# Pairs of state-space groups, moved vector work and a shared norm buffer in a two-block transformer kernel

**Profile.** One profiled execution on the slowest core, in us unless ns is written; L12 is line 12 of the kernel. 1 busy time (PEld: TensorE's weight loads), 2 busy tenths in 40 slices (PEclk: granted clock), 3 DMA queues, 4 the chain that ended last, 5 costly groups with the idle time before them and its releaser, 6 DMA issues. The chain is left out here.

```text
span 2387.7 us, 43594 instructions
## 1 busy us (share of the span) xinstructions
PE 2311.2 (97%) x19759; PEld 1714.8 (72%) x19759; DVE 588.2 (25%) x1339; ACT 321.1 (13%) x669; POOL 170.7 (7%) x240
## 2 busy tenths in 40 slices
PE   8999999999999999999999999999998989999999
PEld 7677778888678774456676767465666867678887
DVE  2432221001333222111010100011013375743334
ACT  0221210000122121000000000000001333220002
POOL 1000000000000013000000000000001153400000
PEclk9999999999999999999999999999999998999999
DMA  8422442426422155999999999999997211065331
GB/s 308 141 71 71 141 177 106 176 88 217 141 95 99 56 209 214 361 413 365 411 412 410 410 404 413 404 413 401 415 412 235 90 37 46 1 229 183 121 106 54
DMA packets 170534, 540.61 MB, mean 226 GB/s; under 512 B 17068, under 2 KB 35022, under 8 KB 153966
## 3 DMA queue, kind: packets, MB, share of 16 engines
q1 hardware_dynamic: 154144, 528.81, 57.9%
q10 hardware_dynamic: 14622, 4.16, 0.7%
q0 software_dynamic: 1584, 4.85, 0.5%
HBM read 532.94 MB, written 4.85 MB: 225 GB/s over the span
## 5 line engine op out<-in xcount | busy, mean ns | idle before, releaser
L183 PE MATMUL bank<-hT,ring 128*128 128x256 f32 (+1 forms) x2736 | 616.4, 383 | 6.5 <-PEq L828 2.8
L183 PEld LDWEIGHTS bank<-hT,ring 128*128 128x128 f32 (+1 forms) x2736 | 517.0, 191 | 89.3 <-issue 15.1
L183 PE MATMUL bank<-ring,moe_he 128*32 128x512 f32 (+2 forms) x6144 | 579.7, 537 | 0.0
L183 PEld LDWEIGHTS bank<-ring,moe_he 128*32 128x32 f32 x6144 | 320.1, 110 | 252.4 <-issue 144.2
L183 PE MATMUL bank<-ring,moe_actT 128*32 128x256 f32 x5352 | 301.1, 379 | 3.9 <-issue 3.4
L183 PEld LDWEIGHTS bank<-ring,moe_actT 128*32 128x32 f32 x5352 | 220.5, 110 | 80.0 <-issue 10.7
L2247 DVE TENSOR_TENSOR moe_act<-moe_silu,bank 128x512 f32<-128x512 f32 (+2 forms) x48 | 26.8, 615 | 538.7 <-PE bank L183 538.7
L183 PE MATMUL bank<-ring 128*128 128x256 f32 (+1 forms) x400 | 89.0, 387 | 7.0 <-DVE ring L632 7.0
L183 PEld LDWEIGHTS bank<-ring 128*128 128x128 f32 (+1 forms) x400 | 74.8, 191 | 18.1 <-issue 7.5
L183 PE MATMUL bank<-cffn_act,ring 128*128 128x256 f32 x352 | 79.6, 379 | 0.0
L183 PE MATMUL bank<-ffn_act,ring 128*128 128x256 f32 x352 | 79.4, 379 | 0.0
(11 more groups left out here) (730 smaller groups left out, 1941.7 us busy)
## 6 DMA issues: line engine op xcount, KB each, us to landing
ring<-in_moe_w_down SPq DMA_DIRECT2D x55, 2048.0 KB, 15.8
ring<-in_moe_w_gate SPq DMA_DIRECT2D x32, 2048.0 KB, 19.9
ring<-in_moe_w_up SPq DMA_DIRECT2D x32, 2048.0 KB, 18.5
ring<-in_w_in SPq DMA_DIRECT2D x29, 2048.0 KB, 8.0
ring<-in_moe_w_gate SPq DMA_DIRECT2D x28, 1536.0 KB, 13.8
ring<-in_moe_w_up SPq DMA_DIRECT2D x28, 1536.0 KB, 10.6
ring<-in_w_up SPq DMA_DIRECT2D x10, 2048.0 KB, 15.4
ring<-in_w_out SPq DMA_DIRECT2D x6, 2048.0 KB, 8.0
```

The lines of the kernel that those rows point to most:

```text
L183: ins = pe.matmul(out, lhsT, rhs, start=start, stop=stop, **kw)
```

**Old kernel.**

| what | value |
|---|---|
| median of 3 runs | 2388.22 us |
| profiled execution | 2389.45 us, span 2387.7 us |
| TensorE busy | 2311.2 us (97%), granted clock 0.982 in the mean |
| VectorE, ScalarE, GpSimd busy | 588.2, 321.1, 170.7 us |
| TensorE idle in 0 to 40 us: on the input, on a VectorE write, on a parameter row | 4.5, 3.7, 2.0 us |
| `bu` matmuls in 2010 to 2100 us, both kinds | 6.8 + 6.1 = 12.9 us busy |
| `y` matmuls in 2010 to 2100 us, four kinds | 5.8 + 5.7 + 5.7 + 5.3 = 22.5 us busy |
| expert matmuls, 128x32 weights, 6144 records with a mean of 537 ns | 579.7 us busy together |

**Reference program.**

```python
def first_block(x, ...):
    for l in range(DEPTH):
        x = x + token_mixing(x, mix_norm_g[l], w_in[l], ...)
        h = rmsnorm(x, ffn_norm_g[l])
        x = x + (swiglu(h, ...) if l % 2 == 0 else moe_swiglu(h, ...))

def token_mixing(x, ...):
    ...
    merged = gts[..., 0, :] * y_pool + gts[..., 1, :] * y_ml + gts[..., 2, :] * y_fox
    return merged @ w_out

def second_block(x, p, ...):
    z_rw, z_nsa, z_s5 = _split(rms_norm(h, pre_mix_norm[i]) @ w_in[i], (RWKV_COLS, NSA_COLS, S5_W))
    o_rw, o_nsa, o_s5 = rwkv7_mixer(...), nsa_mixer(...), s5_mixer(...)
    mix = jnp.concatenate([o_rw, o_nsa, o_s5], axis=-1) @ w_out[i]
    h = h + rms_norm(mix, post_mix_norm[i])
    f = conv_ffn(rms_norm(h, pre_ffn_norm[i]), ...)
    ...

def s5_mixer(u, ...):   # 16 groups of 64 states, 16 channels each
    bu_re = jnp.einsum('gpc,btgc->btgp', bb_re, u)
    bu_im = jnp.einsum('gpc,btgc->btgp', bb_im, u)
    _, _, s_re, s_im = lax.associative_scan(_complex_linear_combine, (a_re, a_im, bu_re, bu_im), axis=1)
    y = einsum('gcp,btgp->btgc', c_re, s_re) - einsum('gcp,btgp->btgc', c_im, s_im) + d * u
    y = gelu(y); val, gate = split(y @ w_glu, 2); return val * sigmoid(gate)
```

**Change tried.** The rest of the constants and of the parameter tables is built in the first block after the set-up. A buffer `kept` carries the scaled norm input from one block into the next in the first half, with the squares made there too. The first gating of the merge is shared by GpSimd and VectorE. In `project` some work changes its order and its engine, in `attend` the late projections and the bonus product move. In `scan`, `bu` and `y` treat two steps together, parts of `out` come earlier in other banks, the affine part of the group norm goes to ScalarE, and the sums of the last norm are taken piece by piece.

```diff
-                pe.wait_ge(m.load_in[1], 16 * m.table_rows)
-                t_done.on(pe.transpose(m.bank[0][:, 0:P], ptab[:, 0, :], m.ident[:]))
+                pe.wait_ge(m.load_in[8], 16)
+                t_done.on(pe.transpose(m.bank[0][:, 0:KD], ptab[0:KD, 0, :], m.ident[0:KD, 0:KD]))
...
+def turn_rest(m, block, ctx):
+
+    counts = m.sb("counts", [P, 16], I32, ctx=ctx)
+    turned, chain, fixed, counted = m.signals(4)
 
     @block.tensor
     def _(pe):
         pe.wait_ge(m.load_in[1], 16 * (m.table_rows + 1))
-        for t in range(1, 4):
+        for t in range(4):
             ins = pe.transpose(m.bank[5][:, t * P:(t + 1) * P], m.ptab[:, t, :], m.ident[:])
         ins.then_inc(turned.sem, 1)
 
     @block.scalar
...
+    @block.gpsimd
+    def _(g):
+        k = Engine(g, chain.sem)
+        k.step(g.memset(m.pair_ones[:], 1.0))
...
-        xg = m.ring[:, SLOTS - 1, 1024:1024 + KD * T].rearrange("p (k n) -> p k n", k=KD)
+        xg = m.kept[:]
...
-                for h in range(2):
+                for h in range(0 if l else 2):
...
+                for k in range(0 if l else KD):
...
+                if early and i == n - 1:
+                    early.gated(v, k, slice(2, 4))
...
     def weigh(self, g):
         k = Engine(g, self.chain.sem)
-        merged, ml = (x[:, 0:4, :] for x in self.br)
         if self.router:
             self.router.clear(g, k)
-        g.wait_ge(self.sig_ready.sem, 1)
-        k.step(g.tensor_tensor(merged, merged, gate_of(self.gates, 0, 0), ALU.mult))
-        g.wait_ge(self.sig_ready.sem, 2)
-        k.step(g.tensor_tensor(ml, ml, gate_of(self.gates, 0, 1), ALU.mult))
-        k.step(g.tensor_tensor(merged, merged, ml, ALU.add))
+        self.gated(g, k, slice(0, 2))
+
+    def gated(self, eng, k, tiles):
+        merged, ml = (x[:, tiles, :] for x in self.br)
+        eng.wait_ge(self.sig_ready.sem, 1)
+        k.step(eng.tensor_tensor(merged, merged, gate_of(self.gates, 0, 0)[:, tiles, :], ALU.mult))
+        eng.wait_ge(self.sig_ready.sem, 2)
+        k.step(eng.tensor_tensor(ml, ml, gate_of(self.gates, 0, 1)[:, tiles, :], ALU.mult))
+        k.step(eng.tensor_tensor(merged, merged, ml, ALU.add))
 
 
 def merge(m, l, ctx, y_fox, gates, br, router):
...
+            squares = router.sq if router else m.hT
+            for q in range(4):
+                act.wait_ge(added.sem, q + 1)
+                act.activation(squares[:, 2 * q:2 * q + 2, :], m.xT[:, 2 * q:2 * q + 2, :], ACT.Square).then_inc(sq_done.sem, 1)
...
+                k.step(ins, added)
+                for c in (2 * q, 2 * q + 1):
+                    to = m.hT if router else m.kept
+                    v.tensor_scalar(to[:, c, :], m.xT[:, c, :], par(m, "ffn_norm_g", l, c), None, ALU.mult)\
+                        .then_inc(xg_done.sem, 1)
...
-        xg = m.sb(f"{name}_xg", [P, KD, T], ctx=ctx)
+        xg = m.sb(f"{name}_xg", [P, KD, T], ctx=ctx) if post else m.kept
...
+                    for c in range(0, KD, 2):
+                        two, x = raw[:, 0, :].rearrange("p (a n) -> p a n", a=2), m.xT[:, c:c + 2, :]
+                        k.step(v.tensor_tensor(two, m.hT[:, c:c + 2, :], compact(m.bank[6][:, 0:T], 2), ALU.mult))
+                        k.step(v.tensor_tensor(x, x, two, ALU.add), x_ready)
...
+                        k.step(ins, h_out)
+                        for c in (2 * q, 2 * q + 1):
+                            v.tensor_scalar(xg[:, c, :], m.xT[:, c, :], par(m, "mix_norm_g", 1, c), None, ALU.mult)
...
+                    act.activation(dc, grown.rearrange("p a (c n) -> p a c n", n=CHUNK)[:, :, :, CHUNK - 1], ACT.Copy)
+                    act.wait_ge(o_ready.sem, 1)
+                    act.activation(mixT[:, 3:5, :], m.bank[4][:].rearrange("p (a n) -> p a n", a=2), ACT.Copy)
+                    act.activation(mixT[:, 5, :], m.bank[5][:, 0:T], ACT.Copy)
...
+                    s.step(v.tensor_reduce(self.nfh, self.levels, AX.X, ALU.max, negate=True))
+                    v.wait_ge(exps.sem, 2)
+                    s.step(v.tensor_tensor(t3, t3, kk, ALU.mult))
+                    s.step(v.tensor_tensor(r[:, 0, :], r[:, 0, :], grown[:, 0, :], ALU.mult))
...
+                    shift(1, "r1", 0)
+                    s.step(v.tensor_tensor(bonus[:, 1, :], bonus[:, 1, :], r[:, 1, :], ALU.mult))
+                    s.step(v.tensor_tensor(r[:, 1, :], r[:, 1, :], grown[:, 1, :], ALU.mult))
                     s.step(v.tensor_tensor(k, k, t1, ALU.mult))
-                    s.step(v.tensor_copy(dc, grown.rearrange("p a (c n) -> p a c n", n=CHUNK)[:, :, :, CHUNK - 1]))
-                    two = lambda x: x[:, 0:2, :]
-                    s.step(v.tensor_tensor(two(bonus), two(bonus), two(r), ALU.mult))
-                    s.step(v.tensor_tensor(two(r), two(r), two(grown), ALU.mult))
-                    v.wait_ge(o_ready.sem, 1)
-                    for p in range(3):
-                        v.tensor_tensor(mixT[:, 3 + p, :], half(4 + p // 2, p % 2), gb[:, 3 * p, :], ALU.mult)
 
...
+                            v.wait_ge(late_out.sem, 6)
+                            v.tensor_tensor(self.sw, vch, bonus, ALU.mult)
...
                     def bu(t):
-                        r = slice(32 * (t % 4), 32 * (t % 4) + 32)
-                        if t >= 2:
-                            pe.wait_ge(bu_used.sem, t - 1)
+                        if t:
+                            pe.wait_ge(bu_used.sem, t)
                         for i in range(2):
-                            ins = pe.matmul(m.bank[4 + t % 2][:, i * T:(i + 1) * T], self.BT[i][r, t // 4, :], us[r, t // 4, :],
-                                            start=True, stop=True)
-                        bu_ready.on(ins)
+                            for u in (t, t + 1):
+                                r = slice(32 * (u % 4), 32 * (u % 4) + 32)
+                                ins = pe.matmul(m.bank[4 + u % 2][:, i * T:(i + 1) * T], self.BT[i][r, u // 4, :], us[r, u // 4, :],
+                                                start=True, stop=True)
+                                if i:
+                                    bu_ready.on(ins)
 
                     def y(t):
-                        pe.wait_ge(pa.sem, t + 1)
-                        pe.wait_ge(pb.sem, t + 1)
+                        pe.wait_ge(pa.sem, t + 2)
+                        pe.wait_ge(pb.sem, t + 2)
                         if t == 0:
                             pe.wait_ge(kv_out.sem, n_chunks)
-                        c = slice(32 * (t % 4), 32 * (t % 4) + 32)
-                        o, A, B = m.bank[6][c, t // 4 * T:(t // 4 + 1) * T], post[t % 2][0], post[t % 2][1]
-                        pe.matmul(o, self.CT[0][:, t // 4, c], A[:, 0, :], start=True, stop=False)
-                        pe.matmul(o, self.CT[2][:, t // 4, c], B[:, 1, :], start=False, stop=False)
-                        pe.matmul(o, self.CT[1][:, t // 4, c], B[:, 0, :], start=False, stop=False)
-                        y_ready.on(pe.matmul(o, self.CT[1][:, t // 4, c], A[:, 1, :], start=False, stop=True))
+                        for n, (C, part, i) in enumerate(((0, 0, 0), (2, 1, 1), (1, 1, 0), (1, 0, 1))):
+                            for u in (t, t + 1):
+                                c = slice(32 * (u % 4), 32 * (u % 4) + 32)
+                                ins = pe.matmul(m.bank[6][c, u // 4 * T:(u // 4 + 1) * T], self.CT[C][:, u // 4, c],
+                                                post[u % 2][part][:, i, :], start=n == 0, stop=n == 3)
+                                if n == 3:
+                                    y_ready.on(ins)
 
                     def out(q, k0, k1):
                         w = m.slab(pe, ("2", "out", q // 4))
                         for k in range(k0, k1):
-                            ins = m.mm(pe, m.bank[q // 2][:, q % 2 * T:(q % 2 + 1) * T], w[:, k, q % 4 * P:(q % 4 + 1) * P],
+                            ins = m.mm(pe, m.bank[OB[q // 2]][:, q % 2 * T:(q % 2 + 1) * T], w[:, k, q % 4 * P:(q % 4 + 1) * P],
                                        mixT[:, k, :], k == 3 and q % 2 == 0, k == KD - 1, out_ready if k == KD - 1 else None,
                                        skip_group_check=True)
+
+                    def summed_up(b):
+                        pe.wait_ge(osq_ready.sem, b + 1)
+                        if b == 0:
+                            pe.wait_ge(copied.sem, 1)
+                        for c in (2 * b, 2 * b + 1):
+                            for j in range(4):
+                                m.mm(pe, m.bank[7][32 * j:32 * j + 32, 0:T // 4], m.ones[:, 0:32], osq[:, c, 64 * j:64 * j + 64],
+                                     c == 0, c == KD - 1, osum_ready if c == KD - 1 and j == 3 else None)
 
                     bu(0)
                     keyed(0)
                     keyed(1)
+                    for q in range(2):
+                        out(q, 3, 6)
                     solve(0)
                     keyed(2)
```

(76 more changed lines are left out.)

174 lines of the change are left out of this document (75 added, 99 removed).

**After the run.** The kernel needs nearly the same time, 0.47% less.

The kernel after takes 2374.88 us (median of 6 runs, 2371.13 to 2378.69) against 2386.89 us before (6 runs, 2377.98 to 2389.54). The ratio is 0.9953, with a 95% interval of 0.994 to 0.9966: 12.0 us faster. The prediction was 28 us faster.

The account below looks back on a forecast made before the run. The prediction took TensorE to bound the kernel nearly everywhere. Its terms summed as 6 + 4 + 2 + 4 + 10 + 2 = 28 us, so 2388 - 28 = 2360 us, with a range of 2343 to 2376 us.

Parts of the forecast that it names:

- Setting up: Set-up at the kernel's start: later constants and the single parameter row should spare 2 us.
- Sharing the gates between GpSimd and VectorE: First half's attention blocks: halving GpSimd's 9.4 us of gating, the rest to VectorE, returns about 6 us.
- The shared norm buffer: Before layer 1 and the dense feed-forward: removes TensorE's wait but lengthens the blocks before, 4 us net.
- The scan block: Second mixing: paired state-space steps overlap, returning 17.7 us of TensorE time, of which 10 us are counted.
- The projection and attention blocks of the second mixing: Moving VectorE's products earlier or to ScalarE gives about 3 us in projection; the attention block gives 1 us more.
- The norm tail and the paired additions: Norm tail and the paired additions before the convolutional feed-forward: give 2 us.
- The strongest way to the other side: Scan block grows some 15 us in lockstep, gating delays attention: about 2398 us; chance 0.03 for slower by over 0.3%.

**Why the prediction was right or wrong.**

The kernel became 12.0 us faster (2386.89 to 2374.88 us, ratio 0.9953, interval 0.994 to 0.9966); 28 us had been forecast, more than twice that. The range, 2343 to 2376 us, held the median only just. The direction was right, and so was the size of the first half's gain (its two layers ahead of the experts), about 10 us where 12 had been forecast. The second mixing (the projection, attention and scan blocks of the second half) brought none of its 14 us, and the norm tail behind it none of its 2.

**The main cause.** The time came from the first half: with its changes alone the kernel was 9.7 us faster (2378.13 against 2387.84 us, ratio 0.996), with the second half's alone 0.6 us (ratio 0.9992, interval 0.9978 to 1.0005). The gain expected of the second mixing went into gaps of TensorE and the half clock that came behind them. Its scan block with the paired state-space steps was 87.9 us long, 88.9 before; with 46 extra matmuls put in its gaps, 11.5 us of added work whose results nobody reads, the clock stayed at its full level from 10 us into the block on and the block took 79.8 us. Of the 14 us forecast for the second mixing the scan block missed 9.0 and the other two blocks 4.9.

**Setting up (later constants, one parameter row loaded alone), 2 us forecast: about right.** The set-up block ended at 9.1 us instead of 13.6, but the first projection then waited 3.6 us on a weight slab, and its end came 1.3 us earlier in the first pair of profiles. Over all profiles it came at 58.2 to 59.8 us with the change and at 61.1 and 61.8 without, about 2.6 us in the mean.

**Sharing the gates between GpSimd and VectorE, 6 us forecast: about right.** TensorE's wait at the end of the two attention blocks of the first half fell from 9.0 to 5.0 us, and these blocks became 3.4 and 2.1 us shorter in the first pair. In the mean over all eight profiles they became 5.0 us shorter together. None of the parts of the first half was run alone.

**The shared norm buffer, 4 us forecast: mis-sized, about 1 us.** It was to take away TensorE's wait on the scaled norm input ahead of the second layer's projection and ahead of the dense feed-forward. The waits moved more than they went: 3.3 us on the norm input became 2.8 us on the end of the block before, in which the scaling is now done, and 2.1 us became 1.7. The two blocks became 0.5 and 0.4 us shorter in the first pair. The rest of the 10.7 us of this pair is 0.7 us in each merge, and 1.7 us in a block that took between 81.7 and 85.1 us with and without the change. All eight profiles agree on the sum of the first half: 912.7 and 914.4 us without its changes, 897.5 to 906.5 us with them, 10.0 us in the mean. The forecast for this half was 6 + 4 + 2 = 12 us.

**The scan block, 10 us forecast: wrong, it gave 1.0 us.** The step was that TensorE, taking the state-space steps in pairs, would need 17.7 us less for them, and that 10 us of it would reach the end of the block. The first part held: the pairs overlap, and TensorE's own time for the state-space inputs and read-outs fell from 12.9 + 22.5 to 5.2 + 12.4 us, 17.8 us less (17.7 forecast). The Trainium skill, "TensorE: Matmul & The Clock Gate", section "Part 3: Packing small matmuls — row/col tiling", states that small matmuls in distinct row or column groups run concurrently; these numbers agree. What failed is the second part, that over half of it would reach the end of the block, and with it the assumption that the stretch at half clock would only shrink. It did shrink at the start (0.79 and 0.87 in the first 10 us, where it had been 0.55 and 0.50), and the start of VectorE's scans came 6.7 us earlier in the block (4.2 us after its begin, not 10.9). But TensorE's freed time then became waits, 3.6 us behind the recurrence and 3.8 us behind the norm, and in the stretches behind them the granted clock was 0.50 to 0.66, that is at 1.2 GHz for much of the time. A first sum over pairs of heads, the means of the norm, took 2.92 us instead of 1.46, VectorE stood 4.64 us for a read-out queued behind it, and the output matmuls behind the norm took 4.54 us instead of 2.86. The norm's reciprocal, 47.3 us into the block, started only 1.6 us earlier than before, and the part behind the norm's result grew from 26.1 to 27.7 us.

What the pairs are worth thus hangs on the clock. With the pairs undone and all else kept, the kernel took 2374.68 us and the block 86.4 us, though the inputs and read-outs took 31.1 us of TensorE instead of 17.6: there the clock was at 1.00 from 20 us into the block to its end. With the pairs and the gaps filled the reciprocal started 40.5 us into the block, where it was 47.1 us without the pairs. At most 3.4 of these 6.6 us are the clock's (it was 0.80 and 0.52 in the two windows of 5 us from 10 to 20 us into the unpaired block), so I estimate the pairs at 3 us or more once the clock holds. The group norm's chain on VectorE is on the path as well: with its 4.95 us reciprocal cut to a few columns, the stretch from its start to the norm's result took 9.3 us instead of 12.9. That block was 79.8 us too, but 4.5 of its 8.1 us came in the parts with unchanged code, ahead of the reciprocal and behind the norm's result, where the clock was higher.

The same page of the Trainium skill states, in "Part 1: The HAM clock gate (the "warmup" mystery)", that the array runs at 1.2 GHz by default and that activity releases the full rate. The trace agrees in both directions: 0.50 to 0.66 behind the gaps, 1.00 when they were filled.

**The projection and attention blocks of the second mixing, 4 us forecast (3 + 1): wrong, 0.9 us longer.** The vector work moved in the projection block did make its chain shorter: its last instruction ended 91.7 us into the block instead of 95.5. But the block then ended with TensorE. The 18-row gate matmuls and a 1.5 us wait now stand right ahead of the transposes, and the clock was 0.50 behind them: the last three groups took 8.5 us. With full-array matmuls in place of the gates the wait was the same, the clock stayed at 1.00, the groups took 4.5 us and the block 92.0 us, against 92.3 to 96.3 us in five profiles with the narrow ones. That is one profile on one side, so it is likely rather than shown. The attention block went from 84.7 to 85.0 us in the first pair, but it is 7 us longer in other profiles of the same code, so 1 us cannot be read there.

**The norm tail and the paired additions, 2 us forecast: wrong, 0.3 us.** The rest of the program behind the scan block took 283.7 and 283.4 us. It was not tried by itself, and which step of it fails stays open.

**The strongest way to the other side did not come.** It was that the pairs make VectorE, GpSimd and TensorE take turns in lockstep, so that the scan block grows by some 15 us. VectorE waited 5.5 us for the paired read-outs, but the block did not grow.

Two things stay open. Whether the order of before would also have run the scan block in some 80 us with its gaps filled was not tried: its clock was 0.50 in three windows of 5 us as well, so how much of the 8.1 us belongs to the new order alone is bounded by the estimate above and not measured. And of the fillers, which of the five places matters was not told apart.

**What to carry to other kernels.**

Time taken off TensorE reaches the end of a stage only if nothing else fills its place. Look for the vector chain that it will then wait for, and test it by cutting one step of it; read that test part by part, since a change of the clock elsewhere in the stage can be as large as the step (4.5 us beside 3.6 here). When work is packed tighter on TensorE, look at the granted clock of the stretch afterwards, since the gaps that open can put the following matmuls at half speed, and those are the ones that something waits for. Matmuls in a gap whose results nobody reads are a cheap test of this, and here they took 8.1 us off one block, in one profile against three; for the whole kernel (2369.22 against 2374.88 us) the intervals overlap, so a gain there is likely rather than shown. And a test that puts work back is read with its clock: undoing the pairs left the time unchanged, with 13.5 us more of matmuls at a higher clock.

**What the runs showed of the hardware that I had not expected.**

- Adding 11.5 us of matmuls shortened a block from 87.9 to 79.8 us. The gaps that they filled were short, 0.8 to 3.8 us.
- Putting 13.5 us of matmuls back (31.1 instead of 17.6 us) left the same block no longer, 86.4 us, with the clock at 1.00 from 20 us on.
- The same code varies with its clock. The attention block of the second mixing was 84.7 to 85.1 us in three profiles and 91.5 to 92.7 us in five, in both orders of the code. In all five long ones the clock was 0.50 to 0.83 in windows of 6 us from 12 to 30 us into the block; in the three short ones it was 1.00 there. Two windows of the kernel with the group norm's reciprocal cut (91.5 us), then the same part of the kernel after (85.0 us):

```profile
1929.10:1935.10 6.00, 6.00 (x59) 4.46 (x58) 2.83 (x6) 1.39 (x5) 5.57 (x7) 0.50 0.00 0
1935.10:1941.10 6.00, 6.00 (x17) 4.40 (x16) 4.58 (x10) 0.99 (x4) 5.26 (x6) 0.54 0.43 142
```

```profile
1931.10:1937.10 6.00, 6.00 (x65) 4.94 (x62) 4.84 (x12) 2.19 (x9) 5.57 (x7) 1.00 0.20 48
1937.10:1943.10 6.00, 5.46 (x110) 4.34 (x108) 4.12 (x9) 1.85 (x4) 5.47 (x6) 1.00 0.80 304
```

So a difference of a few microseconds between two single profiles, block by block, may be the clock's, and TensorE is fully busy in such a stretch (6.00 of 6.00 us) without doing more.
